# Rests on GpSimd in the first stretch alone, and unsplit expert_u tiles behind it

### What does this kernel compute?

```python
def block(xb):                                   # per layer
    q = (xb @ wq).reshape(P, HEADS, 2, D_HALF)
    s = einsum('phcd,ckd->phck', q, sub_keys)    # two sets of 128 keys
    sv, si = top_k(s, 16)
    cand = sv[:, :, 0, :, None] + sv[:, :, 1, None, :]
    fv, fi = top_k(cand, 16)                     # 16 of 16384 experts, for each of 8 heads
    gate = softmax(fv)
    ue, ve = expert_u[eidx], expert_v[eidx]
    act = gelu(einsum('phkd,pd->phk', ue, xb))
    return einsum('phk,phkd->pd', gate * act, ve)
```

### Which lines change?

The fourth field of a phase is the kind of each of its four tiles, the last one the rows fetched beside each. In the second stretch all u tiles become N; in the paired ones both v tiles become D and both u tiles N; in the last two GpSimd's rests go to VectorE or are dropped. Row fetches begin in the second stretch, and the last has fewer. ScalarE writes the latent part of the unsplit h over the columns of the split h that only the queries read; two slots hold whole coefficients.

```diff
 PHASES = (
-    Phase(64, 4, "uuuu", "PPPP", (2, 2, 2, 2), 1, 16, None, 0, (0, 0, 0, 0)),
-    Phase(80, 16, "vuvu", "DPNP", (0, 1, 0, 1), 2, 0, 0, 1, (1, 1, 1, 2)),
-    Phase(144, 16, "vuvu", "DPNP", (0, 1, 0, 1), 3, 0, 1, 2, (1, 1, 1, 2)),
-    Phase(208, 8, "vvvv", "DPNP", (1, 1, 1, 1), None, 0, 2, 3, (1, 1, 1, 1)),
-    Phase(240, 8, "vvvv", "DPNP", (0, 0, 0, 0), None, 0, 3, None, (2, 2, 2, 2)),
+    Phase(64, 4, "uuuu", "NNNN", (2, 2, 2, 2), 1, 16, None, 0, (1, 2, 1, 2)),
+    Phase(80, 16, "vuvu", "DNDN", (0, 1, 0, 1), 2, 0, 0, 1, (1, 1, 2, 1)),
+    Phase(144, 16, "vuvu", "DNDN", (0, 1, 0, 1), 3, 0, 1, 2, (1, 1, 2, 1)),
+    Phase(208, 8, "vvvv", "DNDN", (1, 1, 1, 1), None, 0, 2, 3, (1, 1, 1, 1)),
+    Phase(240, 8, "vvvv", "DDND", (0, 0, 0, 0), None, 0, 3, None, (1, 1, 2, 1)),
 )
-FIRST_DOTS = 80
+FIRST_DOTS = 104
...
+        with ExitStack() as parts:
+            h_plain = parts.enter_context(nc.sbuf_tensor("h_plain", [P, 2 * DC * T], F32))
         h_parts = sb("h_parts", 2 * DC * T, F32R)
+        h_lat = h_plain[:, :].rearrange("p (x c t) -> p x c t", x=2, t=T)[:, :, :, 0:T_CTX]
-        coef_whole = sb("coef_whole", TL)
+        coef_whole = sb("coef_whole", 2 * TL)
...
-                for e in range(N_START, N_START + SPLIT):
-                    rest(e)
...
-                        if e + SPLIT < SEQ_TILES and KIND[e + SPLIT] == "P":
-                            rest(e + SPLIT)
...
-                    round_tile(l, e + SPLIT)
+                    if KIND[e + SPLIT] != "N":
+                        round_tile(l, e + SPLIT)
+                    if e == 16:
+                        for b in range(2):
+                            act.activation(h_lat[:, b], ph[:, :, T_CTX + b * P:T_CTX + (b + 1) * P], ACT.Copy)\
+                               .then_inc(h_whole, 1)
...
+                def whole_product(e, out):
+
+                    r = (N0 + e) % RING * D
+                    for c in range(DC):
+                        mm = pe.matmul(out, ring[:, r + c * P:r + (c + 1) * P], h_lat[:, :, c, :],
+                                       start=(c == 0), stop=(c == DC - 1))
+                    return mm
...
-                                rest_ready(e, stage.kind, i)
                                 pe.wait_ge(gelu_done, val(i, stage.n_u, U0 + stage.uq * JQ + stage.u0 + n + 1))
-                                product(e, bank[(6, 5)[n % 2]][:, 0:TL], range(DC), T_CTX).then_inc(tile_used, 1)
+                                out = bank[(6, 5)[n % 2]][:, 0:TL]
+                                if stage.kind[k] == "N":
+                                    pe.wait_ge(w_land[(N0 + e) % RING], val(i, 16, 16 * ((N0 + e) // RING + 1)))
+                                    whole_product(e, out).then_inc(tile_used, 1)
+                                else:
+                                    rest_ready(e, stage.kind, i)
+                                    product(e, out, range(DC), T_CTX).then_inc(tile_used, 1)
```

More of the change, by code:

```diff
@@ L157, in upto, with whole_v @@
     return sum(KIND[:e + 1].count(k) for k in kinds)
[L160 to L164, removed]
 def split_v(p):
     return [k for k in range(4) if p.what[k] == "v" and p.kind[k] != "N"]
+def whole_v(p):
+    return [k for k in range(4) if p.what[k] == "v" and p.kind[k] == "N"]
+SPLIT_V, WHOLE_V = [], []
+N_SPLIT_V = N_WHOLE_V = 0
+for _p in PHASES:
+    SPLIT_V.append(N_SPLIT_V)
+    WHOLE_V.append(N_WHOLE_V)
+    N_SPLIT_V += _p.bodies * len(split_v(_p))
+    N_WHOLE_V += _p.bodies * len(whole_v(_p))
 def val(i, a, b):
@@ L357, in build_trunk @@
         cwhole = sem("whole_coef_ready")
+        h_whole = sem("whole_latent_h_ready")
         ctx_mm = sem("ctx_h_transposed")
@@ L954, in peer_act @@
                 for at, stage in enumerate(PHASES):
-                    own = split_v(stage)
+                    own, whole = split_v(stage), whole_v(stage)
                     after = PHASES[at + 1].kind if at + 1 < len(PHASES) else None
@@ L967, in coef_copy @@
                         j = val(i, stage.n_v, stage.what[:k].count("v"))
-                        act.activation(coef_whole[:, :],
+                        sl = whole.index(k)
+                        act.activation(coef_whole[:, sl * TL:(sl + 1) * TL],
                                        buf4[:, stage.vq % 2, bass.ds(j, 1), :].rearrange("p o t -> p (o t)"),
@@ L978, in body @@
                                 coef_hi(i + 1, k)
-                            if stage.kind[k] == "N" and not last:
+                            if k in whole and not last:
                                 coef_copy(i + 1, k)
@@ L993, in peer_act @@
                             coef_hi(0, k)
-                        coef_copy(0, stage.kind.index("N"))
+                        for k in whole:
+                            coef_copy(0, k)
                     if stage.vq == 1:
@@ L1476, in values, with whole_values @@
                         mm.then_inc(tile_used, 1)
-                    def whole_values(e):
+                    def whole_values(e, sl):
                         r = (N0 + e) % RING * D
@@ L1481, in whole_values @@
                             for hf in range(2):
-                                mm = pe.matmul(bank[2 * b + hf][:, :], coef_whole[:, b * P:(b + 1) * P],
+                                mm = pe.matmul(bank[2 * b + hf][:, :], coef_whole[:, sl * TL + b * P:sl * TL + (b + 1) * P],
                                                ring[:, r + hf * 512:r + (hf + 1) * 512],
@@ L1504, in body @@
                                 pe.wait_ge(w_land[(N0 + e) % RING], val(i, 16, 16 * ((N0 + e) // RING + 1)))
-                                pe.wait_ge(cwhole, val(i, 1, RESTS["N"] * l + upto("N", e)))
-                                whole_values(e)
+                                pe.wait_ge(cwhole, val(i, len(whole), N_WHOLE_V * l + WHOLE_V[at] + whole.index(k) + 1))
+                                whole_values(e, whole.index(k))
                     if at == 0:
+                        pe.wait_ge(h_whole, 2 * l + 2)
                         pe.wait_ge(route_e, 3 * l + 3)
```

### What does the profiler show before the change?

The page is one execution under the profiler, slowest core; times in us unless marked ns, Lnnn a source line. Parts: engine busy times, 40 slices in busy tenths (PEclk is TensorE's granted clock), DMA queues, the critical chain, the costliest instruction groups (busy, mean ns, idle before and its releaser), DMA issues.

```text
span 3213.5 us, 55722 instructions
## 1 busy us (share of the span) xinstructions
PE 2672.2 (83%) x21996; PEld 2117.4 (66%) x21996; DVE 2495.9 (78%) x4209; ACT 905.1 (28%) x1475; POOL 1626.5 (51%) x923
## 2 busy tenths in 40 slices
PE   7979898998688888887777988997688888877786
PEld 5839584998666666665454546997666666654554
DVE  3534535798779989998877873898789989998787
ACT  3222222444122222222122224443122222221122
POOL 4300001598357767664467002597257666664475
PEclk8959898999799998998888998998799999998898
DMA  6440311355258888885488142354278888874587
GB/s 242 141 172 30 133 56 63 121 176 190 72 194 286 291 280 280 283 274 203 164 300 332 60 150 92 116 183 168 65 243 308 281 277 281 287 256 171 195 325 250
DMA packets 177598, 641.98 MB, mean 200 GB/s; under 512 B 20513, under 2 KB 22561, under 8 KB 177185
## 3 DMA queue, kind: packets, MB, share of 16 engines
q1 hardware_dynamic: 103712, 371.41, 33.6%
q0 software_dynamic: 73728, 268.47, 23.9%
HBM read 637.96 MB, written 1.84 MB: 199 GB/s over the span
## 4 chain that ended last, share of the span: by engine, by line
PE 50%; DVE 27%; DMA 7%; POOL 6%; issue 5%; ACT 3%; SPq 1%; ACTq 0%; DVEq 0%; POOLq 0%
PE banks L1411 21%; PE banks L1473 8%; DVE rows L2006 6%; PE banks L1094 5%; DVE hot_g L1968 4%; PE banks L1352 4%; DVE picks L2013 3%; POOL rows L703 3%; DVE hot_j L1962 3%; DVE hot_i L1958 3%; DMA ring<-in_e_v 3%; PE banks L1166 3%; DVE split L1987 2%; DMA rows<-in_e_v,row_at 2%; ACT split L769 2%
## 5 line engine op out<-in xcount | busy, mean ns | idle before, releaser
L693 POOL TENSOR_TENSOR split<-ring,split 128x1024 fp32r<-128x1024 f32 x352 | 879.8, 2508 | 859.5 <-ACT split L769 855.6
L1411 PE MATMUL banks<-h_parts,split 128*128 128x256 f32 (+1 forms) x6912 | 1012.5, 310 | 10.9 <-POOL h_parts L710 9.5
L1411 PEld LDWEIGHTS banks<-h_parts,split 128*128 128x128 f32 x6912 | 968.5, 210 | 15.1 <-issue 9.1
L769 ACT ACTIVATE split<-ring 128x1024 fp32r<-128x1024 f32 x448 | 471.4, 1053 | 877.2 <-PE banks L1411 556.0
L1473 PE MATMUL banks<-split,coef_parts 128*128 128x512 f32 x1920 | 543.2, 440 | 85.1 <-POOL split L693 54.5
L1473 PEld LDWEIGHTS banks<-split,coef_parts 128*128 128x128 f32 x1920 | 402.6, 216 | 191.0 <-issue 80.6
L703 POOL DMA_INDIRECT rows<-in_e_v,row_at x256 | 317.8, 1241 | 342.5 <-DVE picks L2013 296.0
L703 POOL DMA_INDIRECT rows<-in_u_rows,row_at x256 | 343.4, 1341 | 264.6 <-DVE dots L2006 237.5
L1465 PE MATMUL banks<-hot_g,hot_i 128*128 128x32 f16 x4096 | 144.1, 179 | 320.9 <-DVE gated L1980 301.4
L2013 DVE SCALAR_TENSOR_TENSOR picks<-rows,row_gate,picks 128x1024 f32<-128x1024 f32 x252 | 369.0, 1488 | 49.4 <-DMA rows<-in_e_v,row_at 49.2
L1465 PEld LDWEIGHTS banks<-hot_g,hot_i 128*128 128x128 f16 x4096 | 120.6, 97 | 428.0 <-DVE hot_g L1968 403.8
(11 more groups left out here) (278 smaller groups left out, 2592.7 us busy)
## 6 DMA issues: line engine op xcount, KB each, us to landing
ring<-in_e_u SPq DMA_DIRECT2D x256, 512.0 KB, 4.1
ring<-in_e_v SPq DMA_DIRECT2D x256, 512.0 KB, 6.0
ring<-in_w_tiles SPq DMA_DIRECT2D x167, 512.0 KB, 3.4
arena<-in_w_tiles SPq DMA_DIRECT2D x9, 512.0 KB, 16.2
rows<-in_u_rows,row_at POOLq DMA_INDIRECT x256, 5.9
rows<-in_e_v,row_at POOLq DMA_INDIRECT x256, 6.0
smallm<-in_w_tiles SPq DMA_DIRECT2D x4, 512.0 KB, 9.2
x_sb<-in_x_t SPq DMA_DIRECT2D x2, 768.0 KB, 6.8
```

The lines of the kernel that those rows point to most:

```text
L693: pool.tensor_tensor(split[:, (2 * p_ + 1) * D:(2 * p_ + 2) * D], ring[:, r * D:(r + 1) * D], split[:, 2 * p_ * D:(2 * p_ + 1) * D].bitcas ...
L769: act.activation(split[:, 2 * p_ * D:(2 * p_ + 1) * D], ring[:, r * D:(r + 1) * D], ACT.Copy)\
L1411: mm = pe.matmul(out, part(e, x, c * P, (c + 1) * P), hp4[:, y, c, t0:], start=(c == 0 and x == 0 and y == 0), stop=(c == DC - 1 and x == 1))
```

### What were the times without the change?

| before | |
|---|---|
| median of 3 runs | 3218.76 us (3206.23 to 3219.46) |
| profiled execution, its span | 3215.27 us, 3213.5 us |
| busy: TensorE, VectorE, GpSimd, ScalarE | 2672.2, 2495.9, 1626.5, 905.1 us |
| moved | 641.98 MB, mean 200 GB/s |
| GpSimd rest of a tile (L693) | x352, mean 2508 ns, 879.8 us |
| VectorE rest of a tile (L1987) | x96, mean 1369 ns, 131.4 us |
| VectorE rest of a coefficient (L1997) | x160, mean 529 ns, 84.0 us |
| chain that ended last | PE 50%, DVE 27%, DMA 7%, POOL 6%, issue 5% |

### What was expected?

VectorE, busy 96.0 of 100 us, was taken to bound the paired stretches. Savings of 90 us there and 112 us in the last two, with the second even or up to 15 us worse, gave 3030 us (2950 to 3120).

### Faster or slower?

The kernel now needs 2.9% more time.

| | before | after |
|---|---|---|
| median | 3216.35 us (3206.23 to 3219.46, 4 runs) | 3309.93 us (3290.77 to 3319.04, 4 runs) |
| profiled execution, its span | 3215.27 us, 3213.5 us | 3301.65 us, 3299.8 us |
| busy TensorE, VectorE, GpSimd, ScalarE | 2672.2, 2495.9, 1626.5, 905.1 us | 2708.7, 2128.7, 1070.7, 807.0 us |

After to before the ratio is 1.0289 (95% interval 1.0231 to 1.0346): slower, where 3030 us was forecast. VectorE lost 367 us of busy time and GpSimd 556 us, and the kernel became 94 us longer.

The account below looks back on a forecast made before the run.

Parts of the forecast that it names:

- a paired body of 15.1 us: Paired stretches: a body of four tiles takes 15.1 us, saving 1.4 us for each of 64 bodies, 90 us.
- VectorE at 13 us: Paired stretches: VectorE's work falls from about 15.9 to 13 us a body, two GpSimd rests being gone.
- TensorE at 14.3: Paired stretches: TensorE's work hardly moves, some 14.3 us a body, one of the next limits after VectorE.
- transfers at 14: Paired stretches: nine transfers of 0.52 MB a body take 14 us at an estimated 340 GB/s.
- some waiting: Paired stretches: VectorE also waits in line for two ScalarE roundings instead of one; no separate size given.
- The named way to a slower kernel: Second VectorE rest waits for a late tile, paired body 17.5 us, last stretches gain nothing: about 3280 us; slower 0.05.
- Five chances in a hundred for slower: Whole kernel: chance 0.05 of ending slower, against 0.91 for faster by over 0.5% and 0.04 for within 0.5%.
- VectorE stood still beside GpSimd's rests: Paired stretches: hot_j takes 2.74 us beside a GpSimd rest, 0.29 alone; two rests cost about 4.8 us a body.
- the other stretches: Last two stretches: 3.5 us saved for each of 32 bodies, 112 us; second stretch even or slightly worse.
- a draw or a small loss: Second stretch: loses 16 GpSimd rests, gains 24 row sums a layer; even, or up to 15 us worse together.
- the unsplit u product: Paired stretches: sixteen unsplit records of 256 columns take about 3.60 us, against 3.11 us for a split u tile.

### Why was the prediction wrong?

The main cause: in the paired stretches every v load was issued too late, behind a u load that waited for an unsplit u product to end, and ScalarE, which rounds the v tiles, had to wait for 47 of 49 of them (165.7 us from 920 to 1420 us). With that order of loads the stretches took 1285.5 us over both layers; with each v load put ahead of that u load, and nothing else altered, they took 939.2 us and the kernel 2956.65 us instead of 3309.93.

- **The step that failed: a paired body of 15.1 us, put together from the engines' work.** The sum compared VectorE at 13 us, TensorE at 14.3 and transfers at 14, and added some waiting. As work these held: with the loads reordered a body took 14.7 us, and in the changed kernel, with the same work, 20.1. (TensorE's own terms, 14.4 us before, two products at 0.5 us more and one at 0.7 us less, add up to 14.7 us and not to 14.3; with the loads reordered it was busy for 13.6 us a body at a granted clock of 1.00, so this slip did not decide.) The sum had no term for a loop through several engines, and such a loop (product, load 7.00 us, rounding 1.07, rest 1.22, row sums and gate, next product), 20.2 us in the turn from 1006.66 to 1026.82 us, ended last.
- **What was overlooked in the kernel.** The description of the kernel before took every ring slot to be loaded anew once TensorE has used its tile. That holds for unsplit tiles alone; a split tile's slot is free when its rest is made. Making both u tiles unsplit therefore put two loads that wait for the end of a product into each body, each with a v load behind it in SyncE's queue. One v tile was loaded 10.8 us after its slot had come free.
- **The named way to a slower kernel was near, but had the wrong reason.** It was a second VectorE rest that waits in line for a tile landing late behind the fetched rows, at 17.5 us a body and 3280 us. VectorE did wait for late tiles, 202.8 us between 920 and 1420 us, in layer 0's paired stretches. But the lateness came from when SyncE issued the load. With all four tiles of a body split and four VectorE rests in it, a body took 15.0 us and the kernel 3010.06 us, so neither the number of rests nor the rows was at fault. Five chances in a hundred for slower were too few.
- **Right: VectorE stood still beside GpSimd's rests.** A hot_j (one of the one-hot matrices) took 1515 ns on the mean before and 297 ns after between 920 and 1420 us. The Trainium skill says in "SBUF — State Buffer", section "Who interferes with whom", that a VectorE instruction with two SBUF inputs contends with a GpSimd instruction that reads SBUF, for a port pair that is an exclusive lock; these means agree. From 1000 to 1100 us a body's VectorE time fell from 15.9 us to 12.5 (61.14 us busy, and 432 TensorE records at 88 a body), where 13 was forecast. With the load order alone changed in the kernel before, nothing moved (ratio 0.999, 0.9968 to 1.0011), though ScalarE waited less for loaded tiles (27.9 us instead of 86.6 from 920 to 1420 us): that fits VectorE as the bound there, busy for 95.94 of 100 us, as the prediction had it.
- **Right in sum, not in parts: the other stretches.** 112 us were forecast for the last two stretches and 92.9 came, 88.3 of them in the last and 4.6 in the fourth. (The sum gave these stretches one more VectorE rest a body on average; by the diff it is one in the fourth and two in the last.) For the second stretch a draw or a small loss was forecast; with the first it won 35.4 us. With the paired stretches put back to their old kinds the kernel took 3090.79 us, so these gains stand by themselves.
- **Right at full clock: the unsplit u product.** About 3.60 us was forecast, and it took 3.70 us where it followed another product directly. After a wait it took 5.42 us (see below), which lengthened the loop but wasn't its cause: at 3.70 us the turn of 20.2 us would by estimate still have taken 18.5. With the loads reordered both of the body's products took 3.70.

### What carries over to other kernels?

A change of a tile's kind changes when its buffer comes free; follow that to the queue that refills the buffer, and ask what stands behind the refill in that queue. When the engines' work is summed, walk once around each loop as well (product, release, load, preparation, product) and compare its length with the fullest engine. If, as here (TensorE 76.0 and VectorE 61.1 of 100 us, the DMA engines at 0.68), no engine is near full after the change, look in the chain of waits for a transfer: one reordered list of loads turned a loss of 94 us into a gain of 259.

### What was not expected of the hardware?

TensorE's idle time cost more than itself. In the changed kernel TensorE stood idle for about 5 us in each paired body (5.42 and 4.83 us in two of them), and the unsplit u product right after that took 5.42 us, against 3.70 us for the one that followed a product directly. Over the 100 us the granted clock was 0.83. In the turn shown it was 1.00 (2.4 GHz) while TensorE worked, fell during the idle stretch, and was 0.50 (1.2 GHz) from 1004 to 1010 us, through the first 3.5 us of that u product; from 1010 us on it was 1.00 again. With the loads reordered, TensorE was busy 95.8 of 100 us, the clock was 1.00, and both products took 3.70 us. So about 1.7 us of the body came back with the clock, on top of the wait that was removed.

The transfers had more room than the rows of before showed: from 1000 to 1100 us 333 GB/s at a share of 0.93 with the loads reordered, against 287 GB/s at 0.84 before.
